# A two-layer decoder trunk: pooling differences a beat later, folds behind the third gate, nine norms summed in quads

### What is the reference?

```python
for l in range(DEPTH):
    h = rmsnorm(x, norm_mix_g[l])
    proj = h @ w_in[l]                         # a, q, k, v, forget, c, three gates
    gates = sigmoid(proj[..., OFF_G:] + b_gate[l])
    y_a = pool_mixer(a, pool_w[l], pool_scale[l]) @ w_branch_a[l]
    y_b = forgetting_attention(q, k, v, logf) @ w_branch_b[l]
    y_c = spatial_gating(zc, ...) @ w_branch_c[l]
    merged = gates[..., :D] * y_a + gates[..., D:2*D] * y_b + gates[..., 2*D:] * y_c
    x = x + merged @ w_out[l]
    x = x + cross_attention(rmsnorm(x, norm_xattn_g[l]), rmsnorm(mem, norm_mem_g[l]))
    x = x + square(relu(rmsnorm(x, norm_ffn_g[l]) @ w_ff1[l])) @ w_ff2[l]
return rmsnorm(x, final_norm_g)

def rmsnorm(x, g):                             # over the 1024 channels
    return x * rsqrt(mean(x * x) + EPS) * g

def pool_mixer(a, w, scale):                   # four groups of 64 channels, windows 2, 4, 8, 16
    d = trailing_mean(a, window) - a           # per group
    return (d @ w) * scale
```

### Which lines change?

The pooling difference is a beat later behind its sums, and two poolings are five beats apart instead of three. The fold stands behind the third gate tile instead of behind the second, and in that tile the branches go in the order attention, gating unit, pooled. Nine norms (the cross-attention norms of the first two position tiles in both layers, three norms of the second layer's mixer, the final norms of the first two tiles) add their pair sums once more on VectorE, so that four channel blocks are summed before a matmul with ones: two such matmuls per norm instead of four. The squares of these norms lie in four tiles until their sum is done; all ReLU tiles of the channel MLP use the four tiles that only its first group used before.

```diff
@@ -358,7 +358,7 @@
 
     def norm(n, src, gcol, dst, ready, ring, tw=TT, pair=(), dst_free=()):
 
-        norm_of[n] = (src, gcol, dst, ready, tw, pair, dst_free, 4 if pair else 8)
+        norm_of[n] = (src, gcol, dst, ready, tw, pair, dst_free, 8 if not pair else 2 if n in QUADS else 4)
         ring_of[n] = ring
         Rsr.take(n, s.normed, (n, 7))
 
@@ -366,7 +366,10 @@
         pair = norm_of[n][5]
         for i in range(lo, hi):
             if pair:
-                Tr.take(("nsq", n, i), s.gsum if pair[i // 2] == "pool" else s.dsum, (n, i // 2))
+                if norm_of[n][7] == 2 and i % 2 == 0:
+                    Tr.take(("nsq", n, i), s.dsum, (n, "quad", i // 4))
+                else:
+                    Tr.take(("nsq", n, i), s.gsum if pair[i // 2] == "pool" else s.dsum, (n, i // 2))
                 step("nsq", n, i)
             else:
                 Sqr.take((n, i), s.pnorm, (n, i))
@@ -374,8 +377,13 @@
 
     def nadd(n, lo, hi):
         for j in range(lo, hi):
-            Sqr.take((n, j), s.pnorm, (n, j))
+            if norm_of[n][7] == 4:
+                Sqr.take((n, j), s.pnorm, (n, j))
             step("nadd", n, j)
+
+    def nsum(n, j):
+        Sqr.take((n, j), s.pnorm, (n, j))
+        step("nsum", n, j)
 
     def nmm(n, lo=0, hi=None):
         if lo == 0 and n in ring_of:
@@ -393,7 +401,11 @@
 
     def sides(n):
 
-        if norm_of[n][5]:
+        if norm_of[n][7] == 2:
+            units = [(2.4, lambda: nsq(n, 0, 2)), (2.4, lambda: (nadd(n, 0, 1), nsq(n, 2, 4))), (2.4, lambda: nadd(n, 1, 2)),
+                     (2.4, lambda: (nsum(n, 0), nsq(n, 4, 6))), (2.4, lambda: (nadd(n, 2, 3), nsq(n, 6, 8))), (2.4, lambda: nadd(n, 3, 4)),
+                     (3, lambda: nsum(n, 1)), (8, lambda: nmm(n, 0, 2))]
+        elif norm_of[n][5]:
             units = [(3.4, lambda: nsq(n, 0, 2))] + [(3.4, lambda i=i: (nadd(n, i - 1, i), nsq(n, 2 * i, 2 * i + 2))) for i in (1, 2, 3)]
             units += [(3.4, lambda: nadd(n, 3, 4)), (4, lambda: nmm(n, 0, 4))]
         else:
@@ -425,6 +437,7 @@
     def weight(groups):
         return sum(f[0] for f in groups)
 
+    QUADS = [("xat", 0, 0), ("xat", 0, 1), ("xat", 1, 0), ("xat", 1, 1), ("mix", 1, 0), ("mix", 1, 1), ("mix", 1, 2), ("fin", 0, 0), ("fin", 1, 0)]
     PAIR = ("pool", "dve", "pool", "dve")
 
     def work(a):
@@ -480,7 +493,7 @@
     def pooling(l):
         def one(fc, t):
             take(fb, ("p1", l, fc, t), s.acopy, (l, fc, t))
-            return [[("p1", l, fc, t, 0)], [("p1", l, fc, t, 1)]], [[], [("psum", l, fc, t)], [], [], [("pdiff", l, fc, t)]]
+            return [[("p1", l, fc, t, 0)], [("p1", l, fc, t, 1)]], [[], [("psum", l, fc, t)], [], [], [], [("pdiff", l, fc, t)]]
 
         return [(2, lambda fc=fc, t=t: one(fc, t)) for fc in range(2) for t in range(NTT)]
 
@@ -582,7 +595,7 @@
             at = self.beat + 1
             if p and p[-1][0] == "p1":
                 at = max(at, self.pooled)
-                self.pooled = at + 3
+                self.pooled = at + 5
             for k, lag in enumerate(lags):
                 self.behind.setdefault(at + k, []).extend(lag)
 
@@ -750,16 +763,16 @@
             for t in range(NTT):
                 for br in range(3):
                     e = (l, j, t, br)
-                    if j % 2 == t == 0 and br == 2:
-                        take(every8, ("fold", l, j // 2), s.fold, (l, j // 2))
-                        step("fold", l, j // 2)
                     take(every8, ("gate",) + e, s.sig, e)
                     Txr.take(("gate",) + e, s.added if br == 1 else s.merged, (l, j, t))
                     step("gate", *e)
                 if j == t == 0:
                     take(every8, ("turn", l, 3, 3), s.ao, (l, 3, 3))
                     step("turn", l, 3, 3)
-                for br in range(3):
+                if j % 2 == t == 0:
+                    take(every8, ("fold", l, j // 2), s.fold, (l, j // 2))
+                    step("fold", l, j // 2)
+                for br in (1, 2, 0) if j % 2 == t == 0 else (0, 1, 2):
                     e = (l, j, t, br)
                     take(every8, ("branch",) + e, s.gated, e)
                     step("branch", *e)
@@ -850,7 +863,7 @@
         def ff1(fg, q, jj, t, ring):
             e = (l, fg, q, jj, t)
             take(ring, ("ff1",) + e, s.relu, e)
-            (Tfr if fg == 0 else Tr).take(("ff1",) + e, s.hid, e)
+            Tfr.take(("ff1",) + e, s.hid, e)
             step("ff1", *e)
 
         def ff1_tile(fg, t, ring, lo=0, hi=8):
@@ -954,7 +967,9 @@
                 src, gcol, dst, ready, tw, pair, free, kk = norm_of[n]
                 b = freed(("norm", n)) if j == 0 else bank["norm", n][0]
                 e.wait_ge(s.ones, 0)
-                if pair:
+                if kk == 2:
+                    e.wait_ge(s.dsum, (n, "quad", j))
+                elif pair:
                     e.wait_ge(s.gsum if pair[j] == "pool" else s.dsum, (n, j))
                 else:
                     e.wait_ge(s.square, (n, j))
@@ -1329,7 +1344,7 @@
                 act(out=ps[:, b:b + 2, :], in_=ps[:, b:b + 2, :], func=AF.Exp, scale=-1.0, bias=0.0).then_inc(s.xrden.sem, s.xrden.up(st[1:]))
             elif k == "ff1":
                 fg = st[2]
-                t_ = Tf[freed(Tfr.got[st])] if fg == 0 else Tg[freed(Tr.got[st])]
+                t_ = Tf[freed(Tfr.got[st])]
                 e.wait_ge(s.ff1, st[1:])
                 act(out=t_[:, :], in_=ps[:, bank[st][0], :], func=AF.Relu, scale=1.0, bias=0.0).then_inc(s.relu.sem, s.relu.up(st[1:]))
 
@@ -1360,10 +1375,18 @@
             if k == "nadd" and norm_of[st[1]][5][st[2]] == "dve":
                 n, j = st[1:]
                 tw = norm_of[n][4]
-                out = sq[freed(Sqr.got[n, j])]
+                out = sq[freed(Sqr.got[n, j])] if norm_of[n][7] == 4 else Tg[Tr.got["nsq", n, 2 * j][0]]
                 e.wait_ge(s.square, (n, 2 * j + 1))
                 tt(out=out[:, 0:tw], in0=Tg[Tr.got["nsq", n, 2 * j][0]][:, 0:tw], in1=Tg[Tr.got["nsq", n, 2 * j + 1][0]][:, 0:tw],
                    op=ALU.add).then_inc(s.dsum.sem, s.dsum.up((n, j)))
+            elif k == "nsum":
+                n, j = st[1:]
+                tw, pair = norm_of[n][4:6]
+                out = sq[freed(Sqr.got[n, j])]
+                for half in range(2):
+                    e.wait_ge(s.gsum if pair[2 * j + half] == "pool" else s.dsum, (n, 2 * j + half))
+                tt(out=out[:, 0:tw], in0=Tg[Tr.got["nsq", n, 4 * j][0]][:, 0:tw], in1=Tg[Tr.got["nsq", n, 4 * j + 2][0]][:, 0:tw],
+                   op=ALU.add).then_inc(s.dsum.sem, s.dsum.up((n, "quad", j)))
             elif k == "nout":
                 n, dc = st[1:]
                 src, gcol, dst, ready, tw, pair, free, kk = norm_of[n]
@@ -1529,7 +1552,8 @@
             elif k == "merge":
                 l, j, t = u = st[1:]
                 ta, tb, tc = [Tx[Txr.got[("gate",) + u + (br,)][0]] for br in range(3)]
-                e.wait_ge(s.gated, u + (1,))
+                for br in range(2):
+                    e.wait_ge(s.gated, u + (br,))
                 tt(out=ta[:, :], in0=ta[:, :], in1=tb[:, :], op=ALU.add).then_inc(s.added.sem, s.added.up(u))
                 e.wait_ge(s.added, u)
                 e.wait_ge(s.gated, u + (2,))
@@ -1554,7 +1578,7 @@
                 tt(out=v, in0=ps[:, bank[st][0], :], in1=v, op=ALU.add).then_inc(s.x.sem, s.x.up(("xo", l, j, t)))
             elif k == "ff1":
                 l, fg, q, jj, t = st[1:]
-                t_ = Tf[Tfr.got[st][0]] if fg == 0 else Tg[Tr.got[st][0]]
+                t_ = Tf[Tfr.got[st][0]]
                 if fg == 0 and q >= 2:
                     e.wait_ge(s.xout, (l, 3, 7))
                 e.wait_ge(s.relu, st[1:])
@@ -1636,12 +1660,16 @@
             elif k == "nadd" and norm_of[st[1]][5][st[2]] == "pool":
                 n, j = st[1:]
                 tw = norm_of[n][4]
-                i, free = Sqr.got[n, j]
-                if free is not None:
-                    e.wait_ge(*free)
+                if norm_of[n][7] == 4:
+                    i, free = Sqr.got[n, j]
+                    if free is not None:
+                        e.wait_ge(*free)
+                    out = sq[i]
+                else:
+                    out = Tg[Tr.got["nsq", n, 2 * j][0]]
                 e.wait_ge(s.square, (n, 2 * j + 1))
                 alone(s.gsum, (n, j))
-                h.tensor_tensor(out=sq[i][:, 0:tw], in0=Tg[Tr.got["nsq", n, 2 * j][0]][:, 0:tw], in1=Tg[Tr.got["nsq", n, 2 * j + 1][0]][:, 0:tw],
+                h.tensor_tensor(out=out[:, 0:tw], in0=Tg[Tr.got["nsq", n, 2 * j][0]][:, 0:tw], in1=Tg[Tr.got["nsq", n, 2 * j + 1][0]][:, 0:tw],
                                 op=ALU.add).then_inc(s.gsum.sem, s.gsum.up((n, j)))
             elif k == "psum":
                 l, fc, t = u = st[1:]
```

### What does the profiler show before the change?

One profiled execution on the slowest core, in us unless ns is written; L12 is line 12 of the kernel. 1 busy time (PEld: TensorE's weight loads), 2 busy tenths in 40 slices (PEclk: granted clock), 3 DMA queues, 4 the chain that ended last, 5 costly groups with the idle time before them and its releaser, 6 DMA issues.

```text
span 2370.5 us, 39174 instructions; the slowest of 8 cores (2361.9 to 2370.5 us)
## 1 busy us (share of the span) xinstructions
PE 2271.5 (96%) x13730; PEld 1143.9 (48%) x13948; DVE 1190.9 (50%) x1881; ACT 926.6 (39%) x1414; POOL 280.0 (12%) x296
## 2 busy tenths in 40 slices
PE   6898999999999999999989989999999999999998
PEld 3575654445444444444445756444444444444444
DVE  5664454444456434343666455444445564344357
ACT  5685743324443111202337858332264430303024
POOL 3201200002000010000132021000020000100000
PEclk9999999999999999999999999999999999999998
DMA  8412453334600346221312306433262005732003
GB/s 197 70 20 29 55 134 36 36 36 81 98 1 1 45 58 76 36 37 49 107 51 30 47 11 73 119 43 48 42 108 35 1 1 63 89 39 34 1 19 125
DMA packets 168700, 129.07 MB, mean 54 GB/s; under 512 B 6272, under 2 KB 141568, under 8 KB 168512
## 3 DMA queue, kind: packets, MB, share of 16 engines
q0 software_dynamic: 139488, 81.05, 27.0%
q1 hardware_dynamic: 29024, 45.51, 6.0%
HBM read 190.14 MB, written 16.78 MB: 87 GB/s over the span
## 4 chain that ended last, share of the span: by engine, by line
PE 86%; DVE 4%; issue 3%; DMA 3%; ACT 2%; POOL 2%; DVEq 0%; SPq 0%; ACTq 0%; POOLq 0%
PE ps L1183 19%; PE ps L1171 18%; PE ps L1092 12%; PE ps L1111 5%; PE ps L1158 5%; PE ps L1003 4%; PE ps L1103 4%; PE ps L1139 3%; PE ps L973 3%; PE ps L1020 2%; PE ps L978 2%; DMA wsl<-w_branch_c 2%; PE ps L1083 1%; PE ps L1063 1%; PE ps L961 1%
## 5 line engine op out<-in xcount | busy, mean ns | idle before, releaser
L1171 PE MATMUL ps<-A,wsl 128*128 128x512 bf16 x1756 | 387.8, 379 | 1.9
L1092 PE MATMUL ps<-A,wsl 128*128 128x512 bf16 x1504 | 342.4, 380 | 2.1 <-issue 0.4
L1334 ACT ACTIVATE T<-ps 128x512 f32<-128x512 f32 x192 | 114.0, 596 | 581.9 <-PE ps L1171 574.0
L1183 PE MATMUL ps<-hid,wsl 128*128 128x512 bf16 x1506 | 330.9, 379 | 1.6
L1257 ACT ACTIVATE pb<-ps 128x1024 bf16<-128x1024 f32 (+1 forms) x320 | 278.1, 894 | 102.1 <-PE ps L1003 63.3
L1567 DVE TENSOR_TENSOR x<-ps,x 128x512 f32<-128x512 f32 (+2 forms) x272 | 178.6, 660 | 232.6 <-PE ps L1183 232.5
L1171 PEld LDWEIGHTS ps<-A,wsl 128*128 128x128 bf16 x1792 | 175.3, 98 | 211.2
L1183 PEld LDWEIGHTS ps<-hid,wsl 128*128 128x128 bf16 x1536 | 150.3, 98 | 181.2
L1092 PEld LDWEIGHTS ps<-A,wsl 128*128 128x128 bf16 x1536 | 150.1, 98 | 180.8 <-issue 1.9
L1561 DVE TENSOR_TENSOR hid<-T 128x512 bf16<-128x512 f32 x192 | 137.7, 719 | 198.2 <-ACT T L1334 198.2
L1528 DVE SCALAR_TENSOR_TENSOR T<-T,ps 128x512 f32<-128x512 f32 x128 | 85.0, 686 | 218.8 <-PE ps L1103 215.2
(11 more groups left out here) (155 smaller groups left out, 2712.1 us busy)
## 6 DMA issues: line engine op xcount, KB each, us to landing
wsl<-w_ff POOLq DMA_DIRECT2D x52, 512.0 KB, 5.9
x<-xT SPq DMA_DIRECT2D x64, 256.0 KB, 9.5
wsl<-w_in POOLq DMA_DIRECT2D x30, 512.0 KB, 9.4
wsl<-w_xkv POOLq DMA_DIRECT2D x16, 512.0 KB, 6.3
xsave<-x SPq DMA_DIRECT2D x32, 256.0 KB, 2.9
x<-xsave SPq DMA_DIRECT2D x32, 256.0 KB, 8.6
wsq<-w_qkv POOLq DMA_DIRECT2D x24, 256.0 KB, 6.1
wcr<-w_ff POOLq DMA_DIRECT2D x12, 512.0 KB, 10.5
```

What stands on the lines that cost most here:

```text
L1092: m = mm(ps[:, b, :], lhsT=w[:, dc, j % 2 * 128:j % 2 * 128 + 128], rhs=A[:, dc, cols(t)], start=dc == 0, stop=dc == 7)
L1171: m = mm(ps[:, b, :], lhsT=w[:, dc, jj * 128:jj * 128 + 128], rhs=A[:, dc, cols(t)], start=dc == 0, stop=dc == 7)
L1183: m = mm(ps[:, b, 0:tw], lhsT=w[:, kc, j % 2 * 128:j % 2 * 128 + 128], rhs=hid[:, kc, t * TT + c0:t * TT + c0 + tw], start=kc == 0, stop=k ...
```

### How long did it take before?

| | before |
|---|---|
| median of three runs | 2375.13 us (2373.65 to 2515.13) |
| profiled execution | 2372.09 us; span of its slowest core 2370.5 us |
| TensorE (PE) busy | 2271.5 us, 96% |
| VectorE (DVE) busy | 1190.9 us, 50% |
| ScalarE (ACT) busy | 926.6 us, 39% |
| GpSimd (POOL) busy | 280.0 us, 12% |
| chain that ended last | PE 86%, DVE 4%, issue 3%, DMA 3%, ACT 2%, POOL 2% |

### Did it help?

The edit saved 0.94% of the run time.

The changed kernel takes 2350.44 us (median of 8 runs, 2347.43 to 2367.08); the kernel before, run beside it, 2382.23 us (some of its 8 runs ran in a slower state, at a lower clock, and are left out of the ratio). The ratio is 0.9906, 95% interval 0.9879 to 0.9932: about 22 us of 2375. The profiled execution took 2348.74 us; the spans of its cores went from 2361.9 to 2370.5 us down to 2339.0 to 2347.2 us, by 22.9 us in the mean.

A forecast was written before the change was run, and what follows sets the result against it. The prediction took TensorE, busy for 2271.5 of 2370.5 us, to bound the kernel. Pooling 11, folds 3 and norms 3 us sum to 17 us: 2375 - 17 = 2358 us, range 2346 to 2370.

The forecast's parts named there:

- Pooling: Attention: later difference and wider spacing let the division pass before VectorE's wait; 5 to 6 us per layer, 11 us.
- Folds: Gate stages: one gate tile moved ahead of the fold covers most of TensorE's 6.0 us branch-weight waits; net 3 us.
- Norms: Nine norms drop 18 summing matmuls, 4 to 5.5 us; third addition lengthens each norm's chain; net 3 us.
- The other side: Later differences land before another attention division and squares of the quads stall ScalarE; gains lost, 2380 us.

### Why was the prediction right?

**The outcome and its main cause.** The kernel became about 22 us faster (ratio 0.9906, interval 0.9879 to 0.9932), and most of that, 13.3 us in the mean of the cores, comes from the pooling part, in one stretch of each layer's attention. The larger share of it is the order of two VectorE instructions per layer. Before, in each layer's third head pair, a pooling difference (second channel half, second position tile) stood ahead of an attention division in VectorE's order. It waited 3.36 us for GpSimd, the division behind it came late, and TensorE sat idle 4.82 us for the accumulator that the division frees. After, the division comes first, and that idle time is 1.38 us. With this difference alone moved behind the division, and nothing else changed, the kernel already took 2365.16 us (ratio 0.996) and the two stretches were 8.6 us shorter in the mean. With the whole pooling part alone (a later beat for the differences, wider spacing of the poolings) it took 2357.85 us (0.993), with everything but the pooling part 2364.83 us (0.9955). The Trainium skill, "PSUM — Partial Sum Buffer", section "Engine vs sequencer instructions", says that VectorE's queue is strictly first in, first out. The trace agrees: the division did not start before the difference's two halves and the query casts behind them were done, though the last value matmuls had ended and TensorE had been idle since about 222.1 us (226.96 - 4.82).

**Pooling: 11 us were forecast, 13.3 came** (attention stages with the pooling part alone; they are 14.1 shorter in the full change). The mechanism was as forecast: the division passes before the wait. The size was a little low since the term counted one stall of 4.8 us with 2 us of slow matmuls, less what stays, 5 to 6 us per layer; the stretch around it, from one division to the second after it, shrank from 36.3 us to 29.8, by 6.5 us. The idle time accounts for 3.4 us of this (4.82 - 1.38). The clock accounts for some 2.3 us, by an estimate from the first line below: behind the stall TensorE's granted clock was 0.50 for 4.6 us, the level of 1.2 GHz. In the 10 us from the stall on it was 0.66 in the mean, and 1.00, or 2.4 GHz, in the answering 10 us after. The first two lines are the kernel before and the third the kernel after, from the views by window (columns: window, its length, busy time and instructions of PE, weight loads, DVE, ACT, POOL, granted clock, DMA share, GB/s):

```profile
227.00:231.60 4.60, 4.38 (x27) 2.43 (x29) 1.79 (x3) 2.05 (x2) 0.00 (x0) 0.50 0.01 4
```

```profile
222.00:232.00 10.00, 4.96 (x37) 2.87 (x38) 5.62 (x9) 2.45 (x3) 0.87 (x1) 0.66 0.01 2
```

```profile
220.00:230.00 10.00, 8.56 (x78) 4.51 (x77) 7.88 (x16) 6.36 (x7) 3.37 (x3) 1.00 0.01 2
```

In 10 us TensorE got 78 matmuls done instead of 37, though the two windows do not hold the same mix of shapes. The prediction took the later beat and the wider spacing as one step; run apart, the spacing alone (five beats for three) gives 5.8 of the 6.5 us, because it carries this difference past the division. The difference's own later beat gives 0.7: with the spacing alone an earlier difference waited 3.25 us for GpSimd ahead of the copy of a value projection, and TensorE idled 0.91 us for that copy; with the later beat as well, no wait of TensorE for that copy is left.

**Folds: 3 us were forecast; the gate stages gave 1.5 in the mean of the cores, and about 1 is the move's own.** The forecast was 6.0 us of waits for the branch weights, less a few tenths for each fold's copy. This step rested on one core. The 6.0 us were those of core 0, the slowest one; the other seven had 0 to 2.1 us, and two had none. Where a core had not waited, the fold behind the third gate won nothing, and its two gate stages grew by 0.6 us, with gaps of 0.07 us in front of the pooled branch. On core 0 the gate stages became 8.2 us shorter, but most of that is not the move: in the three other kernels that kept the folds as they were (spacing alone, one difference moved, the pooling part alone) the same core's gate stages were 4.0 to 7.5 us shorter too. There its waits for these weights were 0.7 to 3.3 us in sum instead of 6.0, and another core, 6 or 7, waited longest, 2.5 to 3.0 us at once. What the move does is to even this out. A core's two gate stages took 444.1 to 452.9 us in the four kernels with the folds in the old place, and 444.7 to 445.8 in the two with the new one; the means are 446.1 and 445.1. With the folds moved no core waited for these weights in the full change, and one core 0.6 us in the kernel without the pooling part. That the 3 us lay between the mean and core 0's gain is luck.

**Norms: 3 us were forecast, 6.6 came.** The forecast took 18 matmuls at 0.22 us, 4 us, and then took a microsecond off for the longer chain of additions. Counted at that price, the 18 matmuls are 4.0 of the 6.6 us. The deduction was a mistake: in the stages where only the norms changed nothing got longer, -0.9 and -0.8 us beside the output projection, where four matmuls fell away in each layer (4 x 0.22 = 0.9). And the forecast put at nothing the waits that the four sums had. In the two MLPs the stages became 2.4 and 2.0 us shorter, where six and four matmuls fell away (1.3 and 0.9) and 0.7 to 0.9 us of waits went with them in each; 0.2 to 0.4 us in each stay unexplained (the ReLU tiles changed there too, and no run has that alone). Before, the four sums stood one behind the other and the last waited for its addition, 0.57 and 0.36 us in the first layer's MLP. After, the last addition (on VectorE, from 1123.90) runs beside eight MLP matmuls, and the sums stand behind these:

```profile
1123.87 1.89 PE L1198 MATMUL ps<-hid,wcr 128*128 128x512 bf16 x8
1123.90 0.68 DVE L1388 TENSOR_TENSOR sq<-T,T 128x512 bf16<-128x512 f32 x1
1125.60 0.60 PE L976 MATMUL ps<-sq,ones_bf 128*128 128x512 bf16 x2
```

No wait stands in front of the two sums. The remaining 0.6 us, at the second layer's start, were not traced to a cause.

**The other side** that was feared (differences in front of another division, squares that stall ScalarE, 2380 us) did not come: no wait for a division is above 1.4 us after the change. There are more of them, ten for eight, but they are short.

**The sum**: 17 us forecast, about 22 measured, 2350 us for 2358. The main mechanism was right. Pooling (11 for 13.3) and norms (3 for 6.6) were sized low, the folds (3 for 1.5) high, and 1.5 us of the mean came from a stage that the change does not touch (below) and that no term of the sum held.

### What carries over to other kernels?

When an in-order engine waits, look at what stands behind the waiting instruction. With the poolings only spaced out, VectorE still waited 3.25 us for GpSimd, and TensorE idled 0.91 us for the copy behind it; before, a wait of 3.36 us in front of the division that frees an accumulator left TensorE idle for 4.82 us and then at half its clock for 4.6 us. A wait that you read from the slowest core should be looked up on the other cores before it enters a sum: here the wait that came from program order was 4.8 us on all eight cores, while the waits for the branch weights were 6.0 us on one core and 0 to 2.1 on the others, and fell on other cores in other kernels.

### What did the runs show of the hardware?

The same idle time does or doesn't bring the granted clock down. With only the one pooling difference moved behind the division, TensorE waited 2.09 us for a key cast in the second layer, on core 0 and on core 3 alike. On core 0 the mean granted clock was 0.66 in the 5 us that begin 1 us before that wait's end (columns as above):

```profile
1389.00:1394.00 5.00, 3.93 (x25) 2.09 (x26) 1.60 (x3) 1.11 (x2) 0.00 (x0) 0.66 0.00 0
```

On core 3 it stayed at full speed in the answering 5 us, and the stretch between the two divisions around this place took 31.3 us instead of 33.0:

```profile
1377.60:1382.60 5.00, 3.97 (x42) 2.32 (x43) 1.56 (x3) 2.24 (x4) 0.00 (x0) 1.00 0.00 0
```

The Trainium skill, "TensorE: Matmul & The Clock Gate", section "What's actually happening", lists two states that one sees, 1.2 GHz when the engine is idle or cold and 2.4 GHz when it is busy. The trace agrees where a window holds one state alone: 0.50 granted for 4.6 us in the kernel before, behind the idle time of 4.82 us, and 1.00 in the answering 10 us of the changed kernel. The pairs of score matmuls took 1.04 us in that slow stretch and 0.60 us outside.

The second layer's first MLP stage shows it too. Some 8 us into it TensorE waits 2.3 us for the normalization of the cross-attention's probabilities, on every core of the kernels before and after. Behind this wait ten matmuls of the kernel before took 3.52 us on core 1 and 2.32 on core 2:

```profile
1894.38 3.52 PE L1158 MATMUL ps<-px,H 128*128 128x512 bf16 x10 [2.25 <-DVE px L1547]
```

```profile
1897.04 2.32 PE L1158 MATMUL ps<-px,H 128*128 128x512 bf16 x10 [2.26 <-DVE px L1547]
```

The stage took 74.8 to 75.0 us on seven of eight cores before and 73.2 or 73.3 on all eight after, though nothing in it was changed. With the pooling part alone seven cores took the short time, with everything but the pooling part none. In the first layer's stage of this kind two cores of eight took the short time both before and after. So an earlier change of the order may win or lose 1.7 us far behind it. Each kernel has one traced execution, and why the pooling part should bring the short time was not settled.

The attention has such a place too. Between the last division of the second head pair and the first of the third, in the second layer, five cores took 9.1 us before and three took 6.3, though TensorE waited 1.66 us for the division on core 1 and core 0 alike. Behind that wait the granted clock was 0.59 for 5 us on core 1, one of the five, and 1.00 on core 0, one of the three. After, all eight took 6.3. All eight also took 6.3 with the pooling part alone and with everything but the pooling part, so this gain belongs to neither, and its cause stays open.
